# Moving the modulation products and two weight loads inside the first two tiles of a fused decoder layer

## What was changed

The products of part 3 go ahead of the turns of tile 1, part 4 goes between `Q(1, 0)` and `Q(1, 1)`, part 5 behind `Q(1, 1)`, and part 6 behind the second w_out product of tile 0. PSUM banks and waits follow. The second scale is spread after the last P of tile 1 and no longer between its gates. ScalarE squares the rows of tile 1 between the copies of tile 0. GpSimd issues w_out ahead of the squared decays and the last part of w_ada right behind them, and casts the first convolved rows of tile 1 in the middle of the state copies. VectorE mixes the first half of tile 0 and convolves the first rows of tile 1 before it takes part 4. What is computed stays the same. The wait of the last load is not in the diff: `ada(5)` of GpSimd begins with `need(p_ada, 4)`, which is the end of the products of part 4.

```diff
@@ -331,7 +331,7 @@
         WIDE = {0: 0, 2: 1, 3: 2}
 
         def ada_bank(pi):
-            return {1: 4, 2: 6, 4: 4}.get(pi, 0)
+            return {1: 4, 2: 6, 3: 6, 5: 4}.get(pi, 0)
 
 
         ADA_SLOT = (0, 1, 2, 0, 1, 0)
@@ -414,11 +414,11 @@
                 if pi == 2:
                     need(a_th, 4)
                 elif pi == 3:
+                    need(v_ada, 3)
+                elif pi == 4:
                     need(a_T, 8)
-                elif pi == 4:
+                elif pi == 5:
                     need(a_P, 8)
-                elif pi == 5:
-                    need(a_Z, 4)
                 if pi in (1, 4):
                     for c in range(8):
                         for k in range(8):
@@ -450,7 +450,9 @@
             def bcast(pi):
 
                 need(v_oh, 1)
-                need(v_ada, {0: 1, 2: 4, 3: 4}[pi])
+                need(v_ada, {0: 1, 2: 5, 3: 5}[pi])
+                if pi == 3:
+                    need(a_Z, 4)
                 need(a_bc, WIDE[pi])
                 for half in range(2):
                     ins = pe.matmul(ps[:, half, :], lhsT=onerow[:, :], rhs=row_of(pi)[:, half * 512:(half + 1) * 512], start=True, stop=True)
@@ -487,7 +489,7 @@
                             need(d_t1[i], turned1(k, i))
                     need(a_P, 4 * (k - 1) + (2, 4)[q])
                     if k == 2 and q == 1:
-                        need(v_ada, 5)
+                        need(v_ada, 6)
                 else:
                     need(a_gg, 4 * k + q - 1)
                 for half, sg in ((0, p_X), (1, p_B)):
@@ -504,7 +506,7 @@
                 if k >= 2:
                     need(v_rw, sub(k - 2, 2) + 1)
                 if k == 1:
-                    need(v_ada, 3)
+                    need(v_ada, 4)
                 for gate in range(2):
                     ins = pe.matmul(ps[:, 6 + gate, 0:N], lhsT=wg_sb[:, 2 * q + gate, :], rhs=xcb[:, q % 2, 0:N], start=True, stop=True)
                 ins.then_inc(p_Gt, 1)
@@ -519,7 +521,7 @@
                     need(g_hp, 4 * k + g + 1)
                     need(a_P, 4 * k + g + 1)
                 if k == 0:
-                    need(a_bc, 3)
+                    need(a_bc, 2)
                     need(v_pz, min(g, 2) + 1)
                 if k < NPT:
                     need(v_rw, sub(k - 1, 3) + 1)
@@ -552,7 +554,7 @@
                 elif i >= 2:
                     need(v_rw, sub(k, i - 2) + 1)
                 if k == 0 and i == 1:
-                    need(v_ada, 6)
+                    need(a_bc, 3)
                 for half in range(2):
                     for kk in range(8):
                         ins = pe.matmul(ps[:, lo + half, :], lhsT=mixT[:, kk, i * 128:(i + 1) * 128], rhs=w_out_sb[:, kk, half * 512:(half + 1) * 512],
@@ -637,8 +639,6 @@
                     bcast(2)
                 Q(k, 2)
                 gates(k, 1)
-                if k == 1:
-                    bcast(3)
                 if k >= 1:
                     Z(k - 1, 0)
                 Q(k, 3)
@@ -657,18 +657,20 @@
                 P(k, 2)
                 P(k, 3)
                 if k == 0:
+                    ada(2)
                     for i in range(4):
                         T(1, i)
-                    ada(2)
                     Q(1, 0)
+                    ada(3)
                     Q(1, 1)
-                    ada(3)
+                    ada(4)
                     continue
                 if k == 1:
-                    ada(4)
-                    ada(5)
+                    bcast(3)
                 W(k - 1, 0)
                 W(k - 1, 1)
+                if k == 1:
+                    ada(5)
                 W(k - 1, 2)
                 if k < NPT:
                     Q(k + 1, 0)
@@ -947,8 +949,6 @@
                 if k >= 2:
                     sq2(k - 2, 2)
                     sq2(k - 2, 3)
-                if k == 1:
-                    spread(3, SC2)
                 if k >= 1:
                     evZ(k - 1, 0)
                 evX(k, 3)
@@ -956,17 +956,19 @@
                 if k >= 1:
                     evZ(k - 1, 1)
                 tanh(k, 2)
+                if k == 0:
+                    sq1(1, 0)
                 if k >= 1:
                     evZ(k - 1, 2)
                 evP(k, 0)
+                if k == 0:
+                    sq1(1, 1)
                 evP(k, 1)
                 tanh(k, 3)
                 if k == 0:
                     evP(k, 2)
+                    sq1(1, 2)
                     evP(k, 3)
-                    sq1(1, 0)
-                    sq1(1, 1)
-                    sq1(1, 2)
                     sq1(1, 3)
                     rstd1(1, 0, 4)
                     for q in range(4):
@@ -977,10 +979,10 @@
                     evT(1, 2)
                     evT(1, 3)
                     mult(0, 1)
+                    evX(1, 0)
                     sq1(2, 0)
                     sq1(2, 1)
                     rstd1(2, 0, 2)
-                    evX(1, 0)
                     evG(1, 0)
                     continue
                 evZ(k - 1, 3)
@@ -988,6 +990,8 @@
                 decay(k, 1)
                 evP(k, 2)
                 evP(k, 3)
+                if k == 1:
+                    spread(3, SC2)
                 sq1(k + 1, 2)
                 sq1(k + 1, 3)
                 rstd1(k + 1, 2, 2)
@@ -1304,7 +1308,7 @@
             ev_bin(1)
             for k in range(NT):
                 if k == 1:
-                    ev_ada(3)
+                    ev_ada(4)
                 conv_of(k, 1)
                 if k >= 1:
                     n1(k + 1, 0)
@@ -1331,27 +1335,32 @@
                     n1(1, 1)
                 n1(k + 1, 2)
                 n1(k + 1, 3)
+                if k == 0:
+                    ev_ada(2)
                 if k >= 2:
                     n2(k - 2, 2)
                     n2(k - 2, 3)
-                if k == 1:
-                    ev_ada(4)
-                    ev_ada(5)
                 resid(k - 1, 0)
                 btB(k, 0)
                 btB(k, 1)
                 scan(k, 0)
                 scan(k, 1)
                 if k == 0:
-                    ev_ada(2)
+                    mix(0, 0)
+                    mix(0, 1)
+                    conv_of(1, 0)
+                    ev_ada(3)
                 resid(k - 1, 1)
+                if k == 1:
+                    ev_ada(5)
                 btB(k, 2)
                 btB(k, 3)
                 scan(k, 2)
                 scan(k, 3)
                 resid(k - 1, 2)
-                conv_of(k + 1, 0)
-                for q in range(4):
+                if k:
+                    conv_of(k + 1, 0)
+                for q in range(0 if k else 2, 4):
                     mix(k, q)
                 resid(k - 1, 3)
             n2(NPT - 1, 0)
@@ -1550,20 +1559,22 @@
                     tail_p(k, 2)
                 tail_p(k, 3)
                 if k == 0:
+                    g.wait_ge(p_ada, 3)
+                    g.dma_start(out=w_out_sb[:].rearrange("p k n -> p (k n)"), in_=w_out).then_inc(d_wout, 16)
                     g.wait_ge(v_n1, 8)
                 for q in range(4):
                     decay2(k, q)
+                if k == 0:
+                    ada(5)
                 pool_adds(k, 3)
-                if k == 0:
-                    g.wait_ge(p_ada, 3)
-                    g.dma_start(out=w_out_sb[:].rearrange("p k n -> p (k n)"), in_=w_out).then_inc(d_wout, 16)
                 for q in range(4):
+                    if k == 0 and q == 2:
+                        xcast(1, 0)
+                        tail_c(1, 0)
                     hstate(k, q)
-                if k < NPT:
+                if 0 < k < NPT:
                     xcast(k + 1, 0)
                     tail_c(k + 1, 0)
-                if k == 0:
-                    ada(5)
             load_u(0)
             load_u(1)
             load_u(2)
```

## What the kernel has to compute

```python
mod = einsum('bd,de->be', silu(c), w_ada) + b_ada
sh1, sc1, ga1, sh2, sc2, ga2 = split(mod, 6)
h = rms(x, g_pre1) * (1 + sc1) + sh1
u = h @ w_in                       # three thirds: xb, gb, pb
xc = causal_dwconv(xb)             # 4 taps
hr = rglru(xc)                     # two gates, then a scan over time
lru_out = hr * gelu(gb)
pz = (multiscale_pool(pb) @ w_pool) * pool_scale
m = concat([lru_out, pz]) @ w_out
x = x + ga1 * rms(m, g_post1)
h2 = rms(x, g_pre2) * (1 + sc2) + sh2
up = causal_dwconv(h2 @ w_up)      # then gelu gate, w_down, ga2 and a residual
```

## Where the time went without the edit

| what | us |
|---|---|
| median of 3 runs | 874.75 (874.36 to 875.22) |
| the profiled execution's own time | 873.38 |
| span of its slowest core, core 6 | 871.8 |
| TensorE matmuls busy | 743.6 (85%) |
| VectorE busy | 535.2 (61%) |
| ScalarE busy | 451.1 (52%) |
| GpSimd busy | 266.9 (31%) |
| products of part 3, `ada(2)`, on TensorE | 106.04 to 116.77 |
| products of part 4, `ada(3)`, on TensorE | 123.80 to 129.45 |

### Profiler output for the unedited kernel

The page is one execution under the profiler, slowest core; times in us unless marked ns, Lnnn a source line. Parts: engine busy times, 40 slices in busy tenths (PEclk is TensorE's granted clock), DMA queues, the critical chain, the costliest instruction groups (busy, mean ns, idle before and its releaser), DMA issues.

```text
span 871.8 us, 12972 instructions; the slowest of 8 cores (864.7 to 871.8 us)
## 1 busy us (share of the span) xinstructions
PE 743.6 (85%) x3800; PEld 346.3 (40%) x3800; DVE 535.2 (61%) x809; ACT 451.1 (52%) x860; POOL 266.9 (31%) x315
## 2 busy tenths in 40 slices
PE   0179596897678658599999999999999999999996
PEld 0034222343233334245545454454545444444442
DVE  0025383369597786668888888888888842232232
ACT  3026753667857657466666666666666631211111
POOL 2001281344543734124344434333343320000000
PEclk9989787898989969799999999999999999999999
DMA  9999939343665416852164261212120263224221
GB/s 185 169 168 213 206 67 184 59 161 108 151 205 121 113 71 175 168 146 50 24 122 80 47 117 27 47 26 49 26 49 2 49 181 121 97 97 144 97 97 72
DMA packets 58533, 93.52 MB, mean 107 GB/s; under 512 B 29632, under 2 KB 38220, under 8 KB 57440
## 3 DMA queue, kind: packets, MB, share of 16 engines
q0 software_dynamic: 10848, 35.52, 24.5%
q1 hardware_dynamic: 47064, 55.56, 21.6%
q10 hardware_dynamic: 552, 1.62, 0.6%
HBM read 101.87 MB, written 19.53 MB: 139 GB/s over the span
## 4 chain that ended last, share of the span: by engine, by line
PE 70%; DVE 8%; DMA 7%; issue 7%; ACT 6%; POOL 1%; DVEq 0%; another core or an unknown queue 0%; ACTq 0%; POOLq 0%; SPq 0%
PE ps L597 36%; PE ps L620 17%; DMA sb_stage<-w_ada 4%; PE ps L495 4%; PE ps L434 3%; PE ps L476 2%; DVE sb_rt L1216 2%; DMA modscr<-sb_SC 2%; PE ps L538 1%; PE ps L432 1%; DVE sb_thi L1194 1%; DMA sb_wu<-w_up 1%; PE ps L611 1%; DVE sb_thi L1176 1%; PE ps L558 1%
## 5 line engine op out<-in xcount | busy, mean ns | idle before, releaser
L597 PE MATMUL ps<-sb_h2raw,sb_wu 128*128 128x512 bf16 (+1 forms) x1760 | 335.5, 353 | 2.0 <-ACT sb_h2raw L745 1.7
L597 PEld LDWEIGHTS ps<-sb_h2raw,sb_wu 128*128 128x128 bf16 x1760 | 166.0, 97 | 171.0 <-issue 5.4
L1506 POOL TENSOR_TENSOR sb_fT<-sb_acc 128x510 bf16<-128x510 f32 (+1 forms) x110 | 122.4, 1113 | 221.0 <-ACT sb_acc L894 175.6
L1261 DVE SCALAR_TENSOR_TENSOR sb_acc<-ps,sb_vecs,sb_acc 128x510 f32<-128x510 f32 (+1 forms) x220 | 142.7, 667 | 52.7 <-ACT sb_acc L890 52.7
L890 ACT ACTIVATE sb_acc<-ps,sb_beff,sb_vecs 128x510 f32<-128x510 f32 x176 | 133.5, 777 | 72.4 <-PE ps L597 71.9
L1265 DVE SCALAR_TENSOR_TENSOR sb_acc<-ps,sb_vecs,sb_acc 128x510 f32<-128x510 f32 (+1 forms) x220 | 136.4, 662 | 0.1
L620 PE MATMUL ps<-sb_wdA,sb_fT 128*128 128x512 bf16 x576 | 126.9, 379 | 0.0
L1277 DVE SCALAR_TENSOR_TENSOR sb_rt<-ps,sb_stats,sb_G 128x1024 f32<-128x1024 f32 x16 | 20.5, 1284 | 110.6 <-ACT sb_stats L700 110.6
L620 PEld LDWEIGHTS ps<-sb_wdA,sb_fT 128*128 128x128 bf16 x576 | 56.4, 98 | 68.0
L558 PE MATMUL ps<-sb_w_out_sb,sb_mixT 128*128 128x512 bf16 x272 | 64.9, 397 | 18.5 <-DVE sb_rt L1216 17.2
L901 ACT ACTIVATE sb_rt<-ps 128x1024 f32<-128x1024 f32 x16 | 16.4, 1024 | 121.9 <-PE ps L620 121.9
(11 more groups left out here) (180 smaller groups left out, 787.8 us busy)
## 6 DMA issues: line engine op xcount, KB each, us to landing
sb_stage<-w_ada POOLq DMA_DIRECT2D x6, 2048.0 KB, 59.2
sb_wu<-w_up POOLq DMA_DIRECT2D x22, 512.0 KB, 5.1
sb_x1l<-x1scr SPq DMA_DIRECT2D x17, 512.0 KB, 4.0
yp<-sb_x1l SPq DMA_DIRECT2D x16, 512.0 KB, 2.9
sb_xn<-xp SPq DMA_DIRECT2D x11, 512.0 KB, 8.3
sb_wdA<-w_down POOLq DMA_DIRECT2D x3, 1536.0 KB, 14.7
sb_xr<-xp SPq DMA_DIRECT2D x8, 512.0 KB, 5.5
x1scr<-sb_xr SPq DMA_DIRECT2D x8, 512.0 KB, 4.5
```

The costliest lines, as they stand in the source:

```text
L597: ins = pe.matmul(ps[:, u_bank(n) + h, 0:N], lhsT=wu[:, j % 4, kk, h, :], rhs=h2T[:, kk, c0:c0 + N], start=(kk == 0), stop=(kk == 7))
L1261: c[h] = ch.inc(v.scalar_tensor_tensor(out=a, in0=u_ps(n, h, 1), scalar=v_ffn(h, j, 1), in1=a, op0=ALU.mult, op1=ALU.add))
L1506: g.tensor_tensor(out=fT[:, j, c0:c0 + N], in0=acc[:, n % 3, 0, 0:N], in1=acc[:, n % 3, 1, 0:N], op=ALU.mult).then_inc(g_f, 1)
```

## Forecast, written ahead of the run

TensorE's in-order waits in the first two tiles set the end; w_out's first product starts 6 us sooner, then VectorE's chain leads, only 3.5 us sooner. About 4 us gained gives 870.5 us, range 861 to 878.

## Timing with the edit

About level: a run takes 0.41% more time than it did.

The changed kernel takes 877.86 us (median of 6 runs), the kernel before beside it 874.44 us: a ratio of 1.0041, 95% interval 1.0027 to 1.0056. It is about 3.4 us slower, where 4 us of gain were forecast.

The account below looks back on a forecast made before the run.

Parts of the forecast that it names:

- GpSimd stands still until part 4 is done: Ahead of tile 1's first gate: GpSimd waits for part 4, ending at about 131, to load part 6; pooling sum stands behind.
- the slowest landing: Ahead of tile 1's turns: part 3's weights land 95.1 us after issue at about 6 us, so part 3 comes at 101.
- first Q of tile 1: Behind part 3's 10.7 us at the low clock, tile 1's first Q starts at about 119 instead of 117.
- 7.08 us wait for the second scale: In tile 1, TensorE's 7.08 us wait for the second scale's spread is removed; 2 us of its product run beside other work.
- Step 1: Tile 1's first gate: pooling sum of perhaps 10 us, cast at about 144, gate before at 129.4, some 15 us lost.
- first w_out product: After tile 1's P, which ends at about 169, the first w_out product starts at about 171, 6 us sooner.
- Step 2: From the first w_out product on, VectorE's chain of residuals and scans leads, starting some 3.5 us sooner; about 4 us gained.
- ScalarE's work in front of it: Ahead of VectorE's chain: ScalarE's spread and squares let the chain start only some 3.5 us sooner, with w_out 6 us sooner.
- a way to 879 us: Tile 1's first gate 8 us later still: full 14.4 us pooling sum, part 4 at low clock; slower by over 0.2% 0.21.

## Looking back

### Why the prediction was wrong

It forecast 870.5 us, 4 us faster; 877.86 us were measured against 874.44, 3.4 us slower.

**The main cause** of the slowdown is where GpSimd issues the load of the last w_ada part (part 6). GpSimd's program is in order, and this issue waits for the end of part 4's products. In the changed kernel it stands ahead of tile 0's pooling sum, so GpSimd was idle for 14.89 us, and the sum and the cast that tile 1's first gate reads came late; TensorE waited 11.87 us for that cast. With the issue alone put back behind the cast, and all else of the change kept, the kernel took 863.28 us: 14.6 us less than the changed kernel, and 11 us less than the kernel before. Moved alone in the kernel before, it cost 8.9 us (883.12 us).

**Where the steps held.** The prediction had this wait: GpSimd stands still until part 4 is done, with sum and cast behind it. It also had part 3's weights as the slowest landing, 95.1 us from issue; TensorE did wait for them, 7.49 us on one core, and part 3's products ran at a granted clock of 0.52 in that stretch (101.5 to 112.0), mostly the lower of the two levels, 1.2 GHz. The first Q of tile 1 was forecast 2 us later, at about 119; it came 1.8 us later in the mean over the cores, and at 119.49 on the slowest. The 7.08 us wait for the second scale went away, as forecast.

**Step 1 that failed: the size of the gate's delay.** Forecast: 15 us lost up to the first gate of tile 1, with a pooling sum of some 10 us. Measured, in means over the cores: 17.6 us (36.4 to 54.0 from the end of tile 0's P); the sum took 12.4 us, from 132.98 to 145.37. The first w_out product was forecast 6 us sooner and came 2.9 us sooner (17.6 minus the 20.5 won behind the gate). A part of this is in the forecast's own sum: with the gate at 144 and not 129.4 (14.6 us lost) and 9.1 us won behind it, the end of tile 1's P comes 5.5 us later, at 169.9 and not 169.

**Step 2 that failed: VectorE's chain.** Forecast: from the first w_out product on, the chain of residuals and scans leads, starts 3.5 us sooner and, as nothing is added for it, takes as long as before, so that about 4 us are left. It started only about 1 us sooner: the product was 2.9 us sooner, but the first residual came 7.6 us behind it and not 5.8 (on core 6, 180.41 minus 172.77 against 183.10 minus 177.31). ScalarE's work in front of it was in the forecast, at 2.5 us (6 less 3.5), and cost 2.1 in the mean. And the chain was 4.8 us longer, for which the forecast had no term: from the first residual to tile 2's first gate it took 23.5 us against 18.7. Two causes make up the 4.8 us. GpSimd's pooling sum of tile 1 had been over before the chain began and now ran beside it: two products took 3.00 us and not 1.29, two scans 3.77 and not 2.45, an add 1.63 and not 1.23. With that sum left out the products and scans took 1.28 and 2.44 us, and the stretch from w_out's first product to the gate fell from 31.1 to 28.2 us. The row of part 6, which had been done while VectorE was idle, added 1.21 us to the chain; this is read from the traces, as its move was not tried by itself.

The two steps are the forecast's whole miss of 7.4 us: the product 3 us less early than forecast, and 4 to 5 us of chain that the sum of the forecast did not have. The forecast also named a way to 879 us, with the full 14.4 us of pooling sum and the products of part 4 at the low clock, so that the gate comes 8 us later than in its sum. That 877.86 us lie near this is luck: the gate came 2.6 us later than in the sum, part 4's groups of eight products took 1.90 us, as long as before the change, and the larger part of the miss lay in VectorE's chain. The overlap could have been seen: before the change GpSimd ended its sum of tile 1 at 182.2 and VectorE's first residual started at 183.1, with VectorE idle for 4.34 us ahead of it. A change that starts the w_out product sooner against P, while GpSimd's sum still follows P, puts the two on top of each other.

Of VectorE beside GpSimd, the traces show that instructions with both inputs in SBUF are the ones that got long, and that the residual's product, with one input in PSUM, did not (1.27 us against 1.28, with GpSimd at work beside it only after the change). The Trainium skill's page "SBUF — State Buffer", section "Who interferes with whom", says the same: a VectorE instruction with two SBUF inputs contends with a GpSimd instruction that reads SBUF, as its second input comes through a read interface that the two engines share. The trace agrees: the two products, with both inputs in SBUF, took 3.00 us beside the sum and 1.28 with the sum left out.

**What was moved and paid.** Part 6 behind the second w_out product is a gain of 4.3 us: put back ahead of these products, the kernel took 882.18 us. That is less than half of the 9.5 us by which w_out's first product then came later, because VectorE's chain no longer had GpSimd's sum beside it: the stretch behind that product fell from 31.1 to 25.0 us. A part of the 9.5 us is the clock: on core 6 part 6's products took 10.5 us ahead of the w_out products, at a granted clock of 0.52, and 5.6 us between them, at 1.00; on four other cores they took 7.3 us ahead of them. That the 7.08 us wait for the second scale went away is read from the traces; its move was not tried alone.

Left open: 1.9 of the 4.8 us by which the kernel without tile 1's pooling sum was faster. They are not in VectorE's chain: the traces show the rest of the difference ahead of tile 1's first gate (2.6 us in the mean) and behind tile 2's (0.9), where the two kernels are the same.

### What to carry to other kernels

A load that is issued on an engine which also computes is an instruction in that engine's order: its wait holds up all that is behind it (14.89 us of idle GpSimd here), so look for what the engine does next and who waits for that before the load is put "sooner". When a stage starts earlier on one engine, list what the other engines do in those microseconds, and compare the durations of the same instructions in both traces, not only their starts. A change of many moves can hold a gain and a loss of like size; undoing one move at a time showed 14.6 us in one line here.

### What the runs showed of the hardware

In these traces GpSimd's pooling sum and VectorE slowed each other both ways. Tile 1's sum took 8.0 us before the change, with VectorE idle but for one instruction of 1.21 us, and 10.1 beside VectorE's chain. Tile 0's sum, which has one small instruction more and VectorE at work beside it each time, took 14.5 us in the kernel before, 12.4 in the changed kernel, and 9.9 us on core 6 when the load alone was moved in the kernel before.

A long wait of TensorE cost more than itself here. Behind the 11.87 us wait for the cast the granted clock was 0.50 (148.5 to 153.1), which is the lower level, 1.2 GHz, and the four products that spread the gate took 3.77 us; without such a wait, with the load put back, they took 1.95 us on core 6. In the stretch from 158 to 175 the clock was 1.00 again, 2.4 GHz.
